# Mask, score scale and softmax bias from one custom VectorE instruction per map and token tile

## The diff under test

For the masked kinds (MLA, differential, dilated) one `tensor_tensor_reduce` per map and token tile writes (scores + mask) * -scale and reduces it with a minimum that starts at 3e38; that minimum is the exponential's bias. The separate addition, maxima and scaling are gone for these kinds, as are the waits between them, and the exponential's own scale is -1. Cross attention (`full`) keeps its instructions.

```diff
+FAR = 3e38
...
 i = nc.scalar.activation(prob[:, h % 4, m * width + a:m * width + b], src, ACT.Exp,
-                         bias=stat[:, h % 4, 4 + 2 * m + t:5 + 2 * m + t], scale=scale,
+                         bias=stat[:, h % 4, 4 + 2 * m + t:5 + 2 * m + t], scale=scale if full else -1.0,
                          accum_out=None if kind == "dilated" else stat[:, h % 4, 8 + 2 * m + t:9 + 2 * m + t])
...
 if full:
     link(nc.vector.tensor_reduce(stat[:, b, 0:2], ps[:, 4 + h % 2, :].rearrange("p (t k) -> p t k", t=2), AX, ALU.max))
-else:
-    for m in range(maps):
-        src = ps[:, score_bank(h, m, maps), 0:CW]
-        mask = kc("causal") if kind != "dilated" else kc2("dil_add")
-        link(tt(prob[:, b, m * CW:(m + 1) * CW], src, mask, ALU.add))
-    for m in range(maps):
-        for t, (x, y) in enumerate(tiles):
-            i = nc.vector.tensor_reduce(stat[:, b, 2 * m + t:2 * m + t + 1], prob[:, b, m * CW + x:m * CW + y], AX, ALU.max)
-    link(i)
-ts(stat[:, b, 4:4 + 2 * maps], stat[:, b, 0:2 * maps], -scale, None, ALU.mult).then_inc(s["maxed"], 1)
+    ts(stat[:, b, 4:4 + 2 * maps], stat[:, b, 0:2 * maps], -scale, None, ALU.mult).then_inc(s["maxed"], 1)
+    return
+for m in range(maps):
+    for t, (x, y) in enumerate(tiles):
+        mask = kc("causal", x, y) if kind != "dilated" else kc2("dil_add", x, y)
+        i = nc.vector.tensor_tensor_reduce(prob[:, b, m * CW + x:m * CW + y], ps[:, score_bank(h, m, maps), x:y], mask,
+                                           -scale, FAR, ALU.add, ALU.min, stat[:, b, 4 + 2 * m + t:5 + 2 * m + t])
+i.then_inc(s["maxed"], 1)
```

## The program it belongs to

```python
sc = jnp.einsum('bqhd,bkhd->bhqk', qb, kb).astype(jnp.float32) * scale
p = jax.nn.softmax(jnp.where(mask, sc, -jnp.inf), axis=-1)
...
a = (p[:, :, 0] - lam * p[:, :, 1]).astype(vb.dtype)   # differential: two maps
...
s = jnp.where(mask, s, -jnp.inf)                       # dilated
m = jnp.max(s, axis=-1)
p = jnp.exp(s - m[..., None])
```

## The kernel as it stood

| | before |
|---|---|
| median of three runs | 3006.1 us |
| the profiled execution's span | 3006.8 us |
| TensorE busy (PE) | 2719.2 us, 90% |
| VectorE busy (DVE) | 1932.9 us, 64%, 2216 instructions |
| ScalarE busy (ACT) | 1258.5 us, 42% |
| GpSimd busy (POOL) | 1447.8 us, 48% |
| chain that ended last | PE 66%, DVE 9%, POOL 6%, ACT 3% |

### Profiler output for the unedited kernel

One profiled execution on the slowest core, in us unless ns is written; L12 is line 12 of the kernel. 1 busy time (PEld: TensorE's weight loads), 2 busy tenths in 40 slices (PEclk: granted clock), 3 DMA queues, 4 the chain that ended last, 5 costly groups with the idle time before them and its releaser, 6 DMA issues.

```text
span 3006.8 us, 49670 instructions
## 1 busy us (share of the span) xinstructions
PE 2719.2 (90%) x20691; PEld 2600.9 (86%) x20691; DVE 1932.9 (64%) x2216; ACT 1258.5 (42%) x1431; POOL 1447.8 (48%) x1134
## 2 busy tenths in 40 slices
PE   3998789999985899999988999999779989789999
PEld 3998679999983899999985999999759989589998
DVE  6657867576558865766677665765776555684654
ACT  2444444444434444444455443444434433344443
POOL 0890849749577197494790098396380000000000
PEclk7999889999997899999988999999889989789999
DMA  7775548667663486676660487676535644134453
GB/s 276 255 255 170 187 144 276 234 206 256 220 207 118 142 267 234 211 256 219 218 218 1 161 266 245 205 263 224 173 132 178 203 147 141 56 113 140 142 182 124
DMA packets 357446, 576.23 MB, mean 192 GB/s; under 512 B 22271, under 2 KB 297914, under 8 KB 357178
## 3 DMA queue, kind: packets, MB, share of 16 engines
q1 hardware_dynamic: 357306, 574.29, 56.5%
HBM read 573.20 MB, written 1.05 MB: 191 GB/s over the span
## 4 chain that ended last, share of the span: by engine, by line
PE 66%; DVE 9%; POOL 6%; ACT 3%; issue 2%; DMA 1%; SPq 0%; POOLq 0%; DVEq 0%; ACTq 0%
PE ps L1795 55%; PE ps L1848 3%; POOL mod_acc L662 3%; POOL mod_w L657 2%; PE ps L1854 1%; DVE wlo L1110 1%; PE ps L2183 1%; ACT whi L700 1%; PE ps L1905 1%; DVE z L1263 1%; DMA raw<-in_diff_w_in_dram 1%; DVE z L1241 0%; PE ps L1998 0%; DVE z L1645 0%; DVE z L1524 0%
## 5 line engine op out<-in xcount | busy, mean ns | idle before, releaser
L1110 DVE TENSOR_TENSOR wlo<-raw,whi 128x2048 fp32r<-128x2048 f32 x387 | 969.5, 2508 | 627.9 <-ACT whi L700 626.7
L1795 PE MATMUL ps<-H_hi,whi 128*128 128x256 f32 x3840 | 1097.6, 286 | 41.3 <-issue 17.5
L1795 PE MATMUL ps<-H_lo,whi 128*128 128x256 f32 x3840 | 1092.5, 285 | 0.0
L1795 PE MATMUL ps<-H_hi,wlo 128*128 128x256 f32 x3840 | 1092.2, 284 | 0.0
L700 ACT ACTIVATE whi<-raw 128x2048 fp32r<-128x2048 f32 (+1 forms) x402 | 760.1, 1893 | 658.7 <-DMA raw<-in_ffn_w_in_dram 263.8
L662 POOL TENSOR_TENSOR mod_acc<-mod_acc,mod_w 128x512 f32<-128x512 f32 x450 | 802.6, 1811 | 0.0
L1795 PEld LDWEIGHTS ps<-H_hi,whi 128*128 128x128 f32 x3840 | 742.7, 193 | 48.2 <-issue 45.1
L1795 PEld LDWEIGHTS ps<-H_lo,whi 128*128 128x128 f32 x3840 | 742.8, 193 | 1.2 <-issue 1.0
L1795 PEld LDWEIGHTS ps<-H_hi,wlo 128*128 128x128 f32 x3840 | 742.5, 193 | 0.0
L1795 PE MATMUL ps<-A_hi,whi 128*128 (+1 forms) x1880 | 537.7, 286 | 21.2 <-DVE wlo L1110 21.2
L1795 PE MATMUL ps<-A_hi,wlo 128*128 (+1 forms) x1880 | 535.3, 285 | 0.0
(11 more groups left out here) (351 smaller groups left out, 2852.3 us busy)
## 6 DMA issues: line engine op xcount, KB each, us to landing
raw<-in_ffn_w_in_dram SPq DMA_DIRECT2D x176, 1024.0 KB, 5.5
mod_w<-in_w_mod_dram SPq DMA_DIRECT2D x180, 768.0 KB, 5.4
raw<-in_ffn_w_out_dram SPq DMA_DIRECT2D x88, 1024.0 KB, 4.9
raw<-in_w_gate_up_dram SPq DMA_DIRECT2D x22, 1024.0 KB, 5.1
raw<-in_ssm_w_in_dram SPq DMA_DIRECT2D x20, 1024.0 KB, 7.0
raw<-in_w_in_dram SPq DMA_DIRECT2D x14, 1024.0 KB, 5.0
raw<-in_diff_w_in_dram SPq DMA_DIRECT2D x12, 1024.0 KB, 7.6
raw<-in_w_down_dram SPq DMA_DIRECT2D x11, 1024.0 KB, 4.9
```

What stands on the lines that cost most here:

```text
L1110: tt(wlo[b % RAW][:, r], raw[b % RAW][:, r], whi[b % RAW][:, r].bitcast(F32), ALU.subtract).then_inc(w_lo, 1)
L1795: m = pe.matmul(out, l, r, start=first and i == 0, stop=last and i == 2, skip_group_check=rest)
```

## Timing with the edit

The edit saved 0.67% of the run time.

The changed kernel takes 2989.5 us, median of eight runs (2984.96 to 2990.61), against 3004.6 us for the kernel before in runs beside it (2996.7 to 3016.19). These two medians are 15 us apart. The ratio is 0.9933, with a 95% interval of 0.9918 to 0.9948: 20 us less, between 16 and 25. The gain is thus 15 to 20 us, by the runs of the kernel before that it is held against. The prediction was 2995 us, about 11 us less; it gave 0.77 to a difference within 0.5% and 0.17 to what came, a kernel faster by more than that.

A forecast was written before the change was run, and what follows sets the result against it. It took VectorE to bound the differential stage, mostly TensorE the dilated, GpSimd the MLA stages. Differential 7 to 10 us, dilated 2 and MLA nothing made 9 to 12 us less, a little perhaps going back: 2995 us, between 2986 and 3003.

The forecast's parts named there:

- The differential stage, forecast at 7 to 10 us: Differential stage, chained through VectorE: eight heads gain 0.9 to 1.3 us each, 7 to 10 us for the stage.
- The new instructions of one head: Differential head: two pairs of the new instruction cost 1.4 us, or 1.7 with the reads, against 2.8 us before.
- to come back as waiting for GpSimd: Differential head: some 0.39 of the scaling's 0.56 us is probably waiting for GpSimd; the next scaling meets it, in part.
- the sixteen MLA heads give nothing, since GpSimd ends those stages: Both MLA stages: chained through GpSimd's modulation rows, with no addition, maximum or scaling on the chain, so no gain.
- The dilated stage, forecast at 2 us: Dilated stage, mostly TensorE: a head falls from 1.3 to 0.7 to 0.85 us, some four of eight on the chain.
- The forecast way to the slower side: Differential heads: instruction at half rate, waiting 0.4 us each for GpSimd; 1.6 us more a head, about 3019 us; slower-side chance 0.06.

## Looking back

### Why the prediction was too small

The prediction put the gain at 9 to 12 us; it was 15 to 20. The main cause of the gain is VectorE's shorter way from scores to bias in the differential stage, where VectorE alone sets the time: with the new instruction in that stage alone the kernel took 0.9962 of the time before (0.9950 to 0.9975), and the stage, from its first scores to the remainder of the modulation rows, took 76.5 us instead of 84.7. That part was forecast. What the forecast lacked are mainly the two MLA stages, which were to give nothing and give about 6 us; the dilated stage gives 3.3 us. Together that is 17 to 18 us, beside 18.5 us between the two profiled executions and a ratio that stands for 20 us (16 to 25).

**The differential stage, forecast at 7 to 10 us, gave 8.** Both terms behind it were off, in opposite directions. The new instructions of one head were put at 1.4 to 1.7 us, from the durations of a similar instruction. They take 1.11 us from the first start to the next instruction, as they depend on nothing of each other and overlap by some 0.07 us each, with the reads of the accumulator hidden. The old three steps, addition, maxima and scaling, took 2.81 us in one head of the kernel before, so the gross gain is 1.7 us a head, 13.6 us for eight. Of the gain 0.1 to 0.2 us a head, 1 to 2 us in all, was to come back as waiting for GpSimd; about 5 us did. That the sum came out within the forecast is therefore partly luck. The groups of VectorE in the stage, kernel before and then after, show where (the last columns are busy us and mean ns):

```profile
L1414 DVE TENSOR_SCALAR prob<-prob,stat 128x128 f32<-128x128 f32 x8 | 5.6, 702 | 0.3
L1414 DVE TENSOR_SCALAR prob<-prob,stat 128x256 f32<-128x256 f32 x8 | 5.1, 632 | 0.0
L1412 DVE TENSOR_SCALAR stat<-stat,tiny 128x2 f32<-128x2 f32 x8 | 5.9, 744 | 0.3
```

```profile
L1413 DVE TENSOR_SCALAR prob<-prob,stat 128x256 f32<-128x256 f32 x8 | 7.9, 985 | 0.0
L1413 DVE TENSOR_SCALAR prob<-prob,stat 128x128 f32<-128x128 f32 x8 | 7.7, 966 | 0.3
L1397 DVE CUSTOM_DVE_ANT_0 prob<-ps,K 128x256 f32<-128x256 f32 x16 | 6.6, 414 | 0.0
L1411 DVE TENSOR_SCALAR stat<-stat,tiny 128x2 f32<-128x2 f32 x8 | 5.2, 646 | 0.3
L1397 DVE CUSTOM_DVE_ANT_0 prob<-ps,K 128x128 f32<-128x128 f32 x16 | 4.5, 279 | 0.0
```

The normalisation by the row sums grew from 10.7 to 15.6 us. That shorter heads meet the same GpSimd work more often is the likely reason; no run here tests it. The new instruction itself does not wait: 414 and 279 ns beside GpSimd, and 0.42 and 0.29 us where GpSimd is idle. The Trainium skill, page "SBUF — State Buffer", section "Who interferes with whom", says that a VectorE instruction with at most one operand read from SBUF, outside the two-port modes, doesn't contend with GpSimd, while a `tensor_scalar` in such a mode does; the trace agrees for the new instruction, which reads scores from PSUM and a mask from SBUF, and for the normalisation, 985 ns beside GpSimd against 349 ns in the dilated stage, where GpSimd is idle.

**The step that failed was "the sixteen MLA heads give nothing, since GpSimd ends those stages".** GpSimd did end them, before and after. But its time was not fixed. VectorE splits blocks of weights behind attention, that is, it takes the remainder that ScalarE's rounding leaves; before the change three of these splits fell into GpSimd's modulation rows, and each held GpSimd up for 2.0 us. With attention some 8 us shorter (27 us instead of 35 from the first scores to the last output in the second MLA stage), only two did, and GpSimd's rows were over when the third split was done. Timeline of the kernel after, VectorE and then GpSimd:

```profile
2206.53 6.58 DVE L1111 TENSOR_TENSOR wlo<-raw,whi 128x2048 fp32r<-128x2048 f32 x2 [1.38 <-ACT whi L701]
2229.61 3.17 DVE L1111 TENSOR_TENSOR wlo<-raw,whi 128x2048 fp32r<-128x2048 f32 x1 [16.50 <-ACT whi L701]
2233.52 3.36 DVE L1374 TENSOR_TENSOR mod_lo<-mod_acc,mod_hi_att 128x3072 fp32r<-128x3072 f32 x1 [0.74 <-ACT mod_hi_att L701]
```

```profile
2205.11 5.85 POOL L663 TENSOR_TENSOR mod_acc<-mod_acc,mod_w 128x512 f32<-128x512 f32 x3
2210.93 2.24 POOL L649 TENSOR_TENSOR pool_tick<-cond 128x1 f32<-128x1 f32 x1
...
2226.93 3.71 POOL L663 TENSOR_TENSOR mod_acc<-mod_acc,mod_w 128x512 f32<-128x512 f32 x3
```

The additions of 5.85 us and the one-column addition `pool_tick` of 2.24 us hold one stall each (3.7 and 0.19 without), and the last additions, at 3.71 us, hold none although the third split was already issued: here VectorE waits, 3.17 us for a split that takes 2.3. That this one stall accounts for what the rows gained was shown by leaving attention as it was and holding the third split back until GpSimd was done: both stages then reached the same point 2.1 us sooner (1.9 to 2.0 with the full change), and the kernel took 0.9971 of the time. The Trainium skill, page "SBUF — State Buffer", section "Who interferes with whom", says that a VectorE instruction with two inputs in SBUF contends with a GpSimd instruction that reads SBUF, and that whichever issued first blocks the other; the trace agrees, with GpSimd 2.0 us longer beside a split, and VectorE 0.9 us longer where the addition was there first. It does not settle every case: in the first MLA stage the third split began at 392.8 us, 0.2 us into an addition, and waited through that one and the next as well, 4.46 us in all, while the first split of the second stage, also begun 0.2 us into an addition, waited for that one alone and held up the next.

Why the third split came so late shows in the queue of SyncE, which issues the loads, kernel before and then after:

```profile
2223.55 0.33 SPq L602 DMA_DIRECT2D mod_w<-in_w_mod_dram  x1
2227.56 6.14 SPq L595 DMA_DIRECT2D raw<-in_ffn_w_in_dram  x2
```

```profile
2218.94 0.33 SPq L603 DMA_DIRECT2D mod_w<-in_w_mod_dram  x1
2219.31 1.06 SPq L596 DMA_DIRECT2D raw<-in_ffn_w_in_dram  x2
```

Before, the load of the third block's weights (`raw`) waited until TensorE was done with a buffer, 4.0 us behind the last load of modulation weights, and landed 4.9 us later. After, two weight loads stood ready in the queue behind that modulation load, which waits for GpSimd to free its own buffer. They went out 0.4 us behind it and 0.5 us apart, and the first landed after 8.3 us. So the first two splits moved forward with attention, and the third stayed tied to the end of GpSimd's rows. It is no chance of one execution: in all six MLA stages with shorter attention (three kernels, two stages each) the load follows the modulation load by 0.4 us and one stall is missing; in the eight stages with the old attention time it follows by 2.4 to 4.0 us.

**A part of the MLA gain is TensorE's clock.** Behind the second MLA stage short sums of TensorE lie on the chain. Before, TensorE had run at the upper level (granted clock 1.00) until 6 us before the modulation products and was at the lower level, 0.51 on the average, when the sums ran; after, it had idled for 12 us, ran those products at the lower level, and kept the upper one into the sums. The timeline of TensorE, before and then after:

```profile
2258.03 0.90 PE L1946 MATMUL ps<-K,acc 128*128 128x1 f32 x4 [1.25 <-DVE acc L1247]
2259.78 0.85 PE L1951 MATMUL ps<-K,z 128*128 128x1 f32 x4
2261.35 0.99 PE L1959 MATMUL ps<-K,sq 128*128 128x1 f32 x4
```

```profile
2247.11 0.61 PE L1945 MATMUL ps<-K,acc 128*128 128x1 f32 x4 [1.25 <-DVE acc L1248]
2248.10 0.50 PE L1950 MATMUL ps<-K,z 128*128 128x1 f32 x4
2248.91 0.73 PE L1958 MATMUL ps<-K,sq 128*128 128x1 f32 x4
```

The modulation products ahead of them took 0.7 us longer at the lower level, which that stretch did not feel: the sums begin 13.6 us after the remainder of the rows is taken in both kernels. In all the clock makes 1.8 us between the modulation rows and the norm (33.9 us before; 32.0 to 32.1 in the three kernels whose MLA attention was shorter; 33.8 to 34.0 in two whose wasn't). Behind the first MLA stage this stretch varies by 2.4 us among kernels that are alike there, and nothing is claimed of it.

**The dilated stage, forecast at 2 us, gave 3.3.** The forecast counted four heads of eight, each at its own saving of about 0.5 us. But the first heads are on the chain only while VectorE is slower than TensorE's 3.9 us a head; with the shorter path two of the four heads' first steps leave the chain altogether, and its share of the additions, maxima and scalings, 5.2 us of 31 before, is 1.3 us after, with 0.8 us of ScalarE's exponential in between. TensorE's clock has a part here too: from the transposes of the last head but one to the first product behind the stage are 4.6 us instead of 5.4, at a granted clock of 0.86 instead of 0.64.

**The forecast way to the slower side did not occur.** It had the new instruction at half the rate of its neighbours and waiting for GpSimd; it does neither, at 414 ns for 256 columns beside GpSimd. With the scaling alone taken away, and addition and maxima left as two passes, the kernel took 0.9975 of the time (0.9962 to 0.9988) and the differential stage gained only 2.3 us of 8: there the saved pass pays, not the missing wait.

### What to carry to other kernels

An engine that ends a stage and isn't the one you make faster can still finish sooner: look for intervals in which the faster one blocks it, and ask whether those move out of its way. A load can also be held up by the one ahead of it in its queue, so ask which engine frees that one's buffer. Small independent instructions cost their spacing in the timeline, not the sum of their durations, so size a fusion from the distance between two starts. Where a wait for a neighbour engine is on the chain, count on most of it coming back at the next instruction of the kind that waits.

### What the runs showed of the hardware

The custom instruction adds, scales and reduces 256 columns in 0.42 us, as long as a scalar-tensor-tensor step of 0.42 us, and its read of the accumulator (0.08 us) is hidden behind the next one. A split of a 128x2048 float32 block by VectorE that falls among GpSimd's instructions adds 2.0 us to one of them, to a group of three multiplications (4.07 us instead of 2.05) and to a 128x1 addition (2.24 us instead of 0.19) alike; one that starts in GpSimd's last additions waits for them instead (3.17 us instead of 2.3) and costs GpSimd nothing.
